# Attention whose values are the loaded operand, without output transposes, and one looped text for the overflow path

### What is the reference?

```python
def attend(q, k, v):
    ...
        sc = jnp.einsum('bhgqd,bhkd->bhgqk', qi, k).astype(jnp.float32) * scale
        p = jax.nn.softmax(sc, axis=-1).astype(v.dtype)
        return jnp.einsum('bhgqk,bhkd->bhgqd', p, v)

def ab_mixer(...):
    ...
    o_attn = attend(q, keys, vals).transpose(0, 2, 1, 3).reshape(bn, L, B_HEADS * B_HEAD_DIM)
    out = jnp.concatenate([o_a, o_attn], axis=-1) @ w_out

def moe(h, router_w, router_b, w_gate, w_up, w_down):
    ...            # 16 experts, two of them chosen for each token
    hid = jax.nn.silu(a) * b * gates.T[:, :, None].astype(t.dtype)
    out = jnp.einsum('etf,efd->td', hid, w_down)
```

### Which lines change?

The sums divide the probabilities on VectorE, ahead of the transposes, in place of the output. In `attend` the values are loaded, twice, into the lower and the upper 64 columns of the array, and the transposed probabilities of two heads (256 columns) stream past each copy; the output then has head width on partitions, as `catT` wants it, and ScalarE copies it there. The output transposes are gone, and `SCHED` has a new order. In the overflow branch TensorE's two streams become one loop body that reads the tokens of one stream from a buffer that VectorE fills. Lines of the diff that only drop a buffer, rename semaphores in their list, or are told by these are left out.

```diff
@@ -65,9 +65,9 @@
         SCHED += [("proj", _j, _c)] + _GAPS.get((_j, _c), [])
         SCHED += {(3, 0): [("R", 4)], (5, 2): [("F", 5)], (6, 0): [("F", 6)], (6, 1): [("R", 7)]}.get((_j, _c), [])
 SCHED += [("R", 8), ("U", 1, 1), ("sc", 1), ("R", 9), ("ex1",), ("o",), ("R", 12), ("oss",), ("pT", 1), ("sc", 0),
-          ("ob",), ("ex0",), ("pv", 1), ("op", 0), ("pT", 0), ("op", 1), ("R", 13), ("oT", 1), ("op", 2),
-          ("hy", 0), ("pv", 0), ("op", 3), ("oT", 0), ("R", 14), ("sin",), ("op", 4),
-          ("hy", 1), ("op", 5), ("op", 6), ("F", 15), ("op", 7)]
+          ("ob",), ("ex0",), ("pv", 1), ("op", 0), ("cat", 1), ("op", 1), ("pT", 0), ("R", 13),
+          ("pv", 0), ("cat", 0), ("op", 2), ("hy", 0), ("op", 3), ("R", 14), ("sin",), ("op", 4),
+          ("op", 5), ("hy", 1), ("op", 6), ("F", 15), ("op", 7)]
 
 
 
@@ -828,9 +827,9 @@
                         nc.scalar.copy(pT_s[:, 0:1024], bank(0, 2)).then_inc(q["a_pT"], 1)
                     else:
                         nc.scalar.copy(pT_p, bank(4, 2)).then_inc(q["a_pT"], 1)
-                elif what == "oT":
+                elif what == "cat":
                     s = a[0]
-                    act.wait_ge(q["t_oT"], 2 - s)
+                    act.wait_ge(q["t_pv"], 2 - s)
                     nc.scalar.copy(catT[:, 4:8, s, :], bank(7).rearrange("p (c t) -> p c t", c=4)).then_inc(q["a_cat"], 1)
 
             def moe(l):
@@ -1200,6 +1199,16 @@
             score_max(1, 0, 4, 256, 48)
             take_mod(9)
 
+            def normalize_probs(s):
+
+                probs, sums = (probs_s, small[:, 64:72]) if s else (probs_p, small[:, 72:80])
+                p3 = probs.rearrange("p (h c) -> p h c", h=HB)
+                dve.wait_ge(q["a_exp"], 2 - s)
+                L(v.reciprocal(sums, sums))
+                v.tensor_tensor(p3, p3, sums.rearrange("p (h o) -> p h o", o=1).broadcast_to([P, HB, 256 if s else 128]),
+                                ALU.mult).then_inc(q["d_pn"], 1)
+
+            normalize_probs(1)
             dve.wait_ge(q["a_proj"], 7)
             dve.wait_ge(q["t_o"], 1)
             dve.wait_ge(q["a_osq"], 2)
@@ -1222,17 +1231,10 @@
                 ins = v.tensor_tensor(catT[:, 0:HA, s, :], og[:, s], root[:, s], ALU.mult)
             ins.then_inc(q["d_oA"], 1)
             take_mod(12)
-            for s, b, sums in [(1, 7, 64), (0, 7, 72)]:
-                dve.wait_ge(q["t_pv"], 2 - s)
-                L(v.reciprocal(small[:, sums:sums + 8], small[:, sums:sums + 8]))
-                v.tensor_tensor(otm[:, s * 512:s * 512 + 512].rearrange("p (h c) -> p h c", c=HD),
-                                bank(b).rearrange("p (h c) -> p h c", c=HD),
-                                small[:, sums:sums + 8].rearrange("p (h o) -> p h o", o=1).broadcast_to([P, 8, HD]),
-                                ALU.mult).then_inc(q["d_o"], 1)
-                if s:
-                    fold(15, range(0, 3))
-                    take_mod(13)
-                    fold(15, range(3, 5))
+            normalize_probs(0)
+            fold(15, range(0, 3))
+            take_mod(13)
+            fold(15, range(3, 5))
             router_weights(0)
             fold(15, range(5, 8))
             take_mod(14)
@@ -1417,6 +1419,12 @@
 
                     dve.wait_ge(fb["fb_tr"][l], 1)
                     v.tensor_copy(hs[:, 0:2048], bank(0, 4)).then_inc(fb["fb_hidT"][l], 1)
+                    dve.wait_ge(fb["fb_hidT"][l], 1)
+
+                    def tokens_of(s):
+                        return v.tensor_copy(M["htm"][:, 0:1024].rearrange("p (k t) -> p k t", k=KD), hT[:, :, s, :])
+
+                    tokens_of(0).then_inc(fb["fb_hidT"][l], 1)
                     with dve.Fori(0, NE) as e:
                         for s in range(NS):
 
@@ -1432,7 +1440,7 @@
                                 ins = v.scalar_tensor_tensor(
                                     out=xT[:, k, s, :], in0=bank(0, 2)[:, k * 128:k * 128 + 128],
                                     scalar=modT[:, l, 40 + k, s:s + 1], in1=xT[:, k, s, :], op0=ALU.mult, op1=ALU.add)
-                            ins.then_inc(fb["fb_done"][l], 1)
+                            tokens_of(1 - s).then_inc(fb["fb_done"][l], 1)
                             dve.wait_ge(fb["fb_done"][l], e * 2 + (s + 2))
             moe(0)
 
@@ -1778,7 +1786,7 @@
 
             def turn_probs(s, b, src, nk):
 
-                pe.wait_ge(q["a_exp"], 2 - s)
+                pe.wait_ge(q["d_pn"], 2 - s)
                 nkb = nk // 128
                 for h in range(HB):
                     for kb in range(nkb):
@@ -1790,19 +1798,14 @@
                 pe.wait_ge(q["a_pT"], 2 - s)
                 pe.wait_ge(q["d_pT"], 1)
                 pe.wait_ge(q["a_osqrt"], 1)
-                for h in range(HB):
-                    g = h // 4
+                p4 = pT.rearrange("p (h k t) -> p h k t", h=HB, k=nkb)
+                for g in range(KV):
                     for kb in range(nkb):
-                        c = (h * nkb + kb) * 128
                         vals = ckv[:, 1, g * 64:g * 64 + 64] if kb else A["vb"][:, s * 128 + g * 64:s * 128 + g * 64 + 64]
-                        ins = mm(bank(b)[:, h * 64:h * 64 + 64], pT[:, c:c + 128], vals, start=(kb == 0), stop=(kb == nkb - 1))
+                        for odd in range(2):
+                            ins = mm(bank(b)[64 * odd:64 * odd + 64, g * 256:g * 256 + 256], vals,
+                                     p4[:, 4 * g + odd:4 * g + odd + 3:2, kb, :], start=(kb == 0), stop=(kb == nkb - 1))
                 ins.then_inc(q["t_pv"], 1)
-
-            def turn_out(s, b):
-                pe.wait_ge(q["d_o"], 2 - s)
-                for c in range(4):
-                    ins = tr(bank(b)[:, c * 128:c * 128 + 128], otm[:, s * 512 + c * 128:s * 512 + c * 128 + 128], ident)
-                ins.then_inc(q["t_oT"], 1)
 
             def out_chunk(k8, ks):
 
@@ -1881,8 +1884,6 @@
                 elif what == "pv":
                     pe.wait_ge(q["a_cat"], 1)
                     attend(0, 7, pT_p, 1)
-                elif what == "oT":
-                    turn_out(a[0], 7)
                 elif what == "op":
                     out_part(*a)
                 elif what == "hy":
@@ -2149,22 +2150,23 @@
                             c = k * 256 + s * 128
                             ins = tr(bank(0, 4)[:, c:c + 128], htm[:, s, k * 128:k * 128 + 128], ident)
                     ins.then_inc(fb["fb_tr"][l], 1)
-                    pe.wait_ge(fb["fb_hidT"][l], 1)
+                    pe.wait_ge(fb["fb_hidT"][l], 2)
                     with pe.Fori(0, NE) as e:
-                        for s in range(NS):
+                        with pe.Fori(0, NS) as s:
                             with pe.Fori(0, 2) as w:
                                 pe.wait_ge(fb["fb_in"][l], e * 48 + 48)
-                                pe.wait_ge(fb["fb_done"][l], e * 2 + (s + 1))
+                                pe.wait_ge(fb["fb_done"][l], e * 2 + s + 1)
                                 for k in range(KD):
-                                    ins = mm(ps[:, bass.ds(w + 4, 1), :].rearrange("p o c -> p (o c)"), hT[:, k, s, :],
+                                    ins = mm(ps[:, bass.ds(w + 4, 1), :].rearrange("p o c -> p (o c)"),
+                                             M["htm"][:, k * 128:k * 128 + 128],
                                              ring[:, bass.ds(w, 1), k * 512:k * 512 + 512].rearrange("p o c -> p (o c)"),
                                              start=(k == 0), stop=(k == KD - 1))
                                 ins.then_inc(fb["fb_gate"][l], 1)
-                            pe.wait_ge(fb["fb_hid"][l], e * 2 + (s + 1))
+                            pe.wait_ge(fb["fb_hid"][l], e * 2 + s + 1)
                             for f in range(KF):
                                 ins = tr(bank(6)[:, f * 128:f * 128 + 128], M["fh"][:, f * 128:f * 128 + 128], ident)
                             ins.then_inc(fb["fb_tr"][l], 1)
-                            pe.wait_ge(fb["fb_hidT"][l], e * 2 + (s + 2))
+                            pe.wait_ge(fb["fb_hidT"][l], e * 2 + s + 3)
                             for k in range(KD):
                                 for f in range(KF):
                                     ins = mm(bank(0, 2)[:, k * 128:k * 128 + 128],
```

More of the change, by code:

```diff
@@ L287, in build @@
         pT_p = arena[:, 6144:7168]
-        otm = arena[:, 7168:8192]
         sqk = sqs[:, 0:1280]
@@ L374, in build @@
             d_xn a_h t_lrow a_lrow d_sw t_sw d_dg t_x d_S g_sg t_att d_att t_kcT a_kcT t_U d_state t_o a_osq t_oss a_osqrt d_oA
-            a_qksq d_var a_qksd d_qk t_qkT a_qkT t_sc d_max a_exp t_pT a_pT d_pT t_pv d_o t_oT a_cat d_x
+            a_qksq d_var a_qksd d_qk t_qkT a_qkT t_sc d_max a_exp t_pT a_pT d_pT t_pv d_pn a_cat d_x
             t_log a_htm d_lg a_re d_mask t_pos t_ST d_ST t_htm
```

### What did one profiled run look like?

How to read it: one execution, slowest core, us unless ns; L and a number is a source line. 1 busy time by engine, 2 the same in 40 slices (tenths; PEclk the granted TensorE clock), 3 DMA queues, 4 the chain that set the end, 5 groups by cost and what they waited for, 6 DMA issues and landing times.

```text
span 831.7 us, 13098 instructions
## 1 busy us (share of the span) xinstructions
PE 803.9 (97%) x5588; PEld 502.6 (60%) x5588; DVE 316.2 (38%) x640; ACT 184.3 (22%) x327; POOL 38.4 (5%) x70
## 2 busy tenths in 40 slices
PE   4999999999999999999999999999899999999997
PEld 3876778976555355535546888798653555355534
DVE  1257984645632121211124857481631212121213
ACT  4056114412401110111013222500411101110111
POOL 3200100030300000000000000000120000000000
PEclk8999999999999999999999999999999999999999
DMA  9999785985799999999999969466589999999992
GB/s 328 371 329 366 291 303 211 372 306 217 294 398 427 420 422 423 428 422 421 427 415 386 377 218 330 164 231 276 212 357 422 425 423 422 425 422 426 424 422 116
DMA packets 69221, 292.52 MB, mean 352 GB/s; under 512 B 4017, under 2 KB 6182, under 8 KB 48628
## 3 DMA queue, kind: packets, MB, share of 16 engines
q1 hardware_dynamic: 67156, 289.70, 88.1%
q10 hardware_dynamic: 1248, 1.08, 0.5%
q0 software_dynamic: 768, 1.04, 0.5%
HBM read 290.10 MB, written 1.70 MB: 351 GB/s over the span
## 4 chain that ended last, share of the span: by engine, by line
PE 84%; DVE 7%; DMA 6%; ACT 1%; issue 1%; SPq 0%; DVEq 0%
PE ps L2053 25%; PE ps L2083 12%; PE ps L2198 6%; PE ps L2026 6%; DMA ring<-in_moe_w_gate 5%; PE ps L1677 4%; PE ps L2098 4%; PE ps L1600 4%; PE ps L1671 3%; PE ps L1901 3%; PE ps L1652 3%; PE ps L1811 3%; PE ps L2194 1%; DVE xT L1253 1%; DMA arena<-in_x_sample 1%
## 5 line engine op out<-in xcount | busy, mean ns | idle before, releaser
L2053 PE MATMUL ps<-ring,arena 128*64 128x512 f32 x832 | 224.8, 595 | 0.8 <-DMA ring<-in_moe_w_gate 0.8
L2053 PEld LDWEIGHTS ps<-ring,arena 128*64 128x64 f32 x832 | 73.3, 137 | 107.7 <-issue 107.4
L2083 PE MATMUL ps<-ring,arena 128*64 128x512 f32 x512 | 113.4, 595 | 0.5 <-ACT arena L872 0.5
L1375 DVE SCALAR_TENSOR_TENSOR arena<-ps,arena 128x256 f32<-128x256 f32 x32 | 20.0, 668 | 155.2 <-PE ps L2053 155.2
L2083 PEld LDWEIGHTS ps<-ring,arena 128*64 128x64 f32 x512 | 35.3, 137 | 66.6 <-issue 64.0
L2198 PE MATMUL ps<-hs,ring 128*128 128x256 f32 x320 | 70.5, 380 | 0.0
L2198 PEld LDWEIGHTS ps<-hs,ring 128*128 128x128 f32 x320 | 60.3, 190 | 9.9 <-issue 1.9
L2026 PE MATMUL ps<-arena 128*128 (+1 forms) x512 | 60.5, 276 | 0.0
L2053 PE MATMUL ps<-hs,arena 128*64 128x512 f32 x128 | 58.1, 608 | 2.0 <-DMA ring<-in_moe_w_gate 2.0
L2026 PEld LDWEIGHTS ps<-arena 128*128 128x128 f32 x512 | 58.6, 192 | 2.1 <-issue 1.6
L1385 DVE TENSOR_TENSOR arena<-ps,arena 128x512 f32<-128x512 f32 x28 | 18.0, 686 | 97.6 <-ACT arena L878 97.6
(11 more groups left out here) (331 smaller groups left out, 922.2 us busy)
## 6 DMA issues: line engine op xcount, KB each, us to landing
ring<-in_moe_w_up SPq DMA_DIRECT2D x64, 1024.0 KB, 18.0
ring<-in_moe_w_down SPq DMA_DIRECT2D x64, 1024.0 KB, 14.8
ring<-in_mod_w SPq DMA_DIRECT2D x24, 2048.0 KB, 12.2
ring<-in_moe_w_gate SPq DMA_DIRECT2D x20, 2048.0 KB, 16.1
hs<-in_moe_w_gate SPq DMA_DIRECT2D x8, 2048.0 KB, 18.3
ring<-in_hy_in_w SPq DMA_DIRECT2D x6, 2048.0 KB, 14.6
ring<-in_ab_in_w SPq DMA_DIRECT2D x4, 2048.0 KB, 12.8
arena<-in_moe_w_gate SPq DMA_DIRECT2D x4, 2048.0 KB, 16.4
```

The source lines that it names most:

```text
L1375: v.scalar_tensor_tensor(out=hid4[:, fs], in0=up4[:, fs], scalar=R["gpair"], in1=sg4[:, fs], op0=ALU.mult, op1=ALU.mult).then_inc(q["d_hid ...
L2053: ins = mm(bank(4 + w)[e * 64:e * 64 + 64, :], xg[:, k, e * 64:e * 64 + 64], weights[:, k, :], start=(k == 0), stop=(k == KD - 1))
L2083: ins = mm(bank(6 + half)[e * 64:e * 64 + 64, :], hidT[:, f, e * 64:e * 64 + 64], down_unit(n + 4 + e)[:, f, half * 512:half * 512 + 512], ...
```

### What were the times without the change?

| | before |
|---|---|
| time, median of 3 runs | 832.5 us (831.4 to 833.22) |
| profiled execution: its own time | 833.56 us |
| profiled execution: span | 831.7 us |
| granted TensorE clock, mean of the span | 0.992 of full speed |
| TensorE matmuls (PE) busy | 803.9 us, 97% |
| TensorE weight loads (PEld) busy | 502.6 us, 60% |
| VectorE (DVE) busy | 316.2 us, 38% |
| ScalarE (ACT) busy | 184.3 us, 22% |
| read from HBM | 290.10 MB, 351 GB/s over the span |
| instruction queue q8 | 37 packets, 0.61 MB |

### What did the forecast say?

TensorE was taken to bound the stretch around the attention: 2.6 + 1.5 + 1.2 = 5.3 us saved, most of a 0.75 us wait gone, some 0.7 us given back; net 5.1 us, 832.5 to 827.4 us, range 825.9 to 829.8 us.

### Faster or slower?

The edit saved 0.63% of the run time.

| | before | after |
|---|---|---|
| time, median | 831.95 us (830.9 to 833.22, 4 runs) | 826.36 us (826.2 to 827.76, 4 runs) |
| ratio | | 0.9937, 95% interval 0.9920 to 0.9954 |
| profiled execution: span | 831.7 us | 825.9 us |

A forecast was written before the change was run, and what follows sets the result against it.

The forecast's parts named there:

- TensorE bounds the stretch and its time passes on: Around the attention: the chain's waits are nearly all matmuls, so the 5.3 us taken off TensorE come off the end.
- The rival named in the prediction: Expert stage: DMA at share 1.01 sets its end, TensorE waits the 5 us, time stays 832.5 us; "the same" given 0.08.
- The new products' price of 0.88 and 0.44 us: Products of probabilities and values: 0.88 us latent, 0.44 us context, in place of 3.52 and 1.94, saving 2.6 + 1.5 us.
- The claim behind the price: Latent stream's 8 matmuls of 256 columns: two can run side by side in the array's halves, about 0.22 us per set.
- The transposes' 1.2 us: Attention output: each output transpose stood on the chain for 0.59 us and goes, saving TensorE 1.2 us.
- the network layer's wait of 0.75 us: Second network layer: its 0.75 us wait should mostly go, since VectorE's folds no longer wait for the context product.
- The 0.7 us given back to VectorE: First output product arrives before VectorE's 1.28 us of products for the recurrence are done, giving some 0.7 us back.
- the added division hides in VectorE's gap: Added normalization on VectorE: 2.6 us for 2048 elements, against 7.40 us of idle time before L1209.
- the overflow branch's text brings nothing: Overflow branch: it isn't entered, so its shorter text brings nothing that is counted.

### Why the prediction's time was right and three of its steps were not

The measured gain of 5.2 us (ratio 0.9937, interval 0.9920 to 0.9954) comes from TensorE time taken out of layer 0's attention: 3.95 us by the traces, inside the interval of 3.8 to 6.7 us; the remaining 1.2 us are not assigned. In this change it reaches the end because the overflow branch's text became a loop as well. With the new attention and the branch's long text the kernel took 833.64 us, no faster than before; with the old attention and the looped text 833.71 us; with both 826.36 us.

**That TensorE bounds the stretch and its time passes on: right.** From the start of the latent products (probabilities times values of the latent tokens) to the last third of the output projection, the chain takes 36.84 us in place of 40.79 us. Doing the new products twice lengthened them and the stage by the same 2.59 us. The rival named in the prediction, that the weights' DMA sets the end of the experts whatever TensorE does ahead of it, did not come: the transfer of the gate weights on the chain near the end of layer 0's experts starts at 389.23 us in place of 394.59 us, and TensorE's wait for it is 2.0 us before and after.

**The new products' price of 0.88 and 0.44 us: wrong, they take 1.88 and 1.01 us.** The prediction priced them by a row of the router's sums of squares, 8 matmul instructions in 0.43 us, and took these for 8 products. In float32 every product stands in the trace as two matmul instructions: the old latent stream, 16 products, is x32, and the new one, 8 products, is x16. So twice the passes were to be priced; two neighbouring passes take 1.88 / 8 = 0.235 us, close to the 0.22 us assumed. The products save 1.64 + 0.93 = 2.57 us, not 4.1 us. The claim behind the price, that neighbours in the two halves of the array overlap, holds: with all products of the lower half issued ahead of those of the upper, the latent products took 2.79 us, as only two of the four pairs still ran side by side.

The Trainium skill, in TensorEngine Tiling (Array Packing), sections When to Use Tiling and Theoretical Speedup, advises to swap the loaded and the streamed operand where the streamed one has 64 columns, for up to twice the speed; an estimate by it is 3.52 / 2 = 1.76 us and 1.94 / 2 = 0.97 us. The trace agrees, with 1.88 and 1.01 us.

**The transposes' 1.2 us and the network layer's wait of 0.75 us: right, both are gone. The 0.7 us given back to VectorE: did not come.** The latent products end at 156.55 us, later than priced, and VectorE's 1.29 us of products for the recurrence, from 154.71 us, are done before that. The true sum is 2.57 + 1.18 + 0.75 = 4.5 us, less 0.55 us in small pieces (two halves of output products take 1.93 and 1.92 us, where two took 1.73 us each, and opening the accumulators takes 0.19 in place of 0.08 us), which is the 3.95 us. The prediction's own terms, 5.3 + 0.75 - 0.7 us, give 5.35 us; its 5.1 us counts some 0.5 us for a wait that "should mostly go". That 5.1 us came so close to the 5.2 us measured is in good part luck: an overpriced saving, a loss that did not come and the spread between executions.

**That the added division hides in VectorE's gap: right.** For the latent tokens it takes 2.29 us, and of the 7.40 us of idle time 1.40 us is left.

**That the overflow branch's text brings nothing: wrong in the way that matters most.** TensorE must jump over that text twice, at the end of each layer's experts. With the new attention and the long text it stood still there for 3.6 us, with an instruction packet arriving during the stall; a granted clock of 0.68 behind it brought the loss to 4.9 us, and the second jump cost 0.8 us more. The cause of the stall is where the jump starts and lands, not how much text there is: with 64 small instructions added at the very start of that kernel, so that all later text lay where it lies in the kernel before, the stall vanished and the time was 828.03 us, 3.1 us (1.7 to 4.5 us) under the kernel before as measured beside it. And the kernel before, with 128 instructions more in the branch that it never enters, rose to 840.5 us, with waits of 3.7 and 0.6 us at the two jumps in its fastest execution; these cost 3.9 us there, and the rest of the rise is not explained.

The size of the step follows from a count. TensorE's text before, counted in the built program, has 9650 instructions (a float32 product is four of them, two loads and two matmuls), and the instruction queue moved 37 packets of together 0.61 MB; after the change 9228 instructions came in 36 packets, and with the longer branch 9906 in 38. So a packet holds about 256. Counted in packets of 256, the jumps go:

| kernel | first jump | second jump | stalls |
|---|---|---|---|
| before | 19.89 to 21.48 | 35.97 to 37.56 | none |
| attention alone | 19.64 to 21.23 | 35.72 to 37.31 | both |
| whole change | 19.64 to 20.53 | 35.02 to 35.91 | none |
| looped text alone | 19.89 to 20.78 | 35.27 to 36.16 | none |
| attention alone, text shifted | 19.89 to 21.48 | 35.97 to 37.56 | none |
| before, longer branch | 19.89 to 21.98 | 36.47 to 38.56 | both |

The start of the count is not known. With any offset from 0.11 to 0.28 added to all, every jump that stalls skips a whole packet, and every other one lands in the same packet or the next; the looped text's jumps, 0.89 of a packet long, can do nothing else. That the next packet is fetched ahead, and one beyond it only on demand, is an inference from this table and from the packet's time: it came within the stall where TensorE stood still, and some 6 us ahead of the landing in the kernel before. That the stall hangs on the place is shown by the last two rows.

The Trainium skill, in Advanced Engine Details and Errata, section ISA Cache, gives instruction cache lines of 16 KB, 256 instructions. The trace agrees: 0.61 MB in 37 packets is 16.5 KB each.

Three things stay open: why the looped text alone measured 0.16% slower than before without a stall at the jumps in its trace, why the kernel with its products done twice measured 832.14 us, some 3 us more than its longer products explain, and what the slower executions of the kernel with the longer branch spent beyond the two stalls.

### What carries over to other kernels?

Before pricing products by a row, find out how many instructions of the trace one product of that type makes. A change that adds or removes instructions on an engine moves all of its later text, and a branch that is not entered is not free: look behind it for a wait for issue (time in which the engine waits for nothing that the profile shows), and keep its text short enough that, by the inference above, the jump lands in the neighbouring 256 instructions. When one half of a change measures as nothing, look at what its text moved before calling the half useless.

### What did the runs show of the hardware?

A jump over code that is not entered cost TensorE 3.2 us at full clock (18.11 against 14.87 us between the same pieces) when, by the count above, it skipped a packet of text, and at most 0.01 us when it did not. The text of the expert loop, 651 instructions, spans more than two packets and is run several times, yet the whole program of 9650 instructions moved 37 packets, so the loop was not fetched anew each time.

Products in the two halves of the array ran side by side even where the program had others between them. With the eight latent products ordered half by half, four and four, the upper half's first two ran beside the lower half's last two, and the eight took 2.79 us against 1.88 us in alternating order; with two products per half the order made no difference (1.02 against 1.01 us).

A short standstill of TensorE can cost more than itself, but need not. After the 3.6 us stall of the new attention with the long text the granted clock was 0.68 of full speed, a mix of the levels of 1.2 and 2.4 GHz, and 16 instructions took 5.41 us; after a stall of 3.65 us in the kernel with the longer branch the clock stayed at 1.00 and they took 3.72 us. After waits of 2.0 us for weights the next 64 instructions took 15.65 us in some executions and 13.95 us in others.
